# A third pipeline stage in the attention blocks of a hybrid decoder layer

### What does this kernel compute?

```python
# three branches: (window, dilation) = (128, 1), (512, 4), (2048, 16); 128 queries a block
kb, vb = band(ks), band(vs)          # the block's own 128 keys and the 128 before, by stride
logits = einsum('nbqhd,nbkhd->nbhqk', qb, kb) * HD_ATT ** -0.5 + bias
logits = where(valid, logits, -inf)
p, lse = softmax_stats(logits)
o = einsum('nbhqk,nbkhd->nbqhd', p, vb)
# branches are mixed by softmax(lse): the sum of the unnormalised branches over the sum of denominators
```

### What was edited?

K/V slots and K slots go from four to eight. `stage1` is split: `stage1a` loads and transposes Q, `stage1b` does the scores, the exponentials and the product. The loop issues, in one round, the K/V load and `stage1a` of block m, `stage1b` of block m-1, and `stage2` of block m-2; the pipeline is drained once at the end.

```diff
-    kvt = [AY_.get(1032, BF16) for _ in range(4)]
+    kvt = [AY_.get(1032, BF16) for _ in range(8)]
     qt = [AY_.get(512, BF16) for _ in range(2)]
-    KT = [AY_.get(512, BF16) for _ in range(4)]
+    KT = [AY_.get(512, BF16) for _ in range(8)]
...
-        s = cnt["kv"] % 4
+        s = cnt["kv"] % 8
...
-    def stage1(bi, dil, r, m, scur, sprev):
+    def stage1a(bi, dil, r, m):
...
         P.add("dve", f_copy(QTo[qs][64:128, :], psb[tb][64:128, 0:512]), r=["ps%d" % tb], w=["QT%d" % qs])
+        return qs
+
+    def stage1b(info):
+        bi, dil, r, m, scur, sprev, qs = info
         bs_ = cnt["blk"] % 2
...
-    pend = None
+    pendA = None
+    pend2 = None
+    sprev = None
...
         for r in range(dil):
-            sprev = load_kv(bi, dil, r, -1)
             for m in range(min(nblk, enable.get("B_nm", 99))):
+                if m == 0:
+                    sprev = load_kv(bi, dil, r, -1)
                 scur = load_kv(bi, dil, r, m)
-                cur = stage1(bi, dil, r, m, scur, sprev)
-                if pend is not None:
-                    stage2(pend)
-                pend = cur
+                qs = stage1a(bi, dil, r, m)
+                infoA = (bi, dil, r, m, scur, sprev, qs)
+                if pendA is not None:
+                    cur2 = stage1b(pendA)
+                    if pend2 is not None:
+                        stage2(pend2)
+                    pend2 = cur2
+                pendA = infoA
                 sprev = scur
-    if pend is not None:
-        stage2(pend)
+    if pendA is not None:
+        cur2 = stage1b(pendA)
+        if pend2 is not None:
+            stage2(pend2)
+        pend2 = cur2
+    if pend2 is not None:
+        stage2(pend2)
```

### What did one profiled run look like?

One profiled execution on the slowest core, in us unless ns is written; L12 is line 12 of the kernel. 1 busy time (PEld: TensorE's weight loads), 2 busy tenths in 40 slices (PEclk: granted clock), 3 DMA queues, 4 the chain that ended last, 5 costly groups with the idle time before them and its releaser, 6 DMA issues.

```text
span 2525.5 us, 27674 instructions; the slowest of 8 cores (2509.1 to 2525.5 us)
## 1 busy us (share of the span) xinstructions
PE 1412.2 (56%) x7779; PEld 710.2 (28%) x7857; DVE 1278.9 (51%) x2188; ACT 517.0 (20%) x864; POOL 531.3 (21%) x634
## 2 busy tenths in 40 slices
PE   0567788888500035555556132233388898898842
PEld 0444334444200025554430011111133233233210
DVE  0223345665256654454459534444355655655666
ACT  0222223333200017544320011111111011011110
POOL 1332232322011120000003200000032232232267
PEclk9778998999755558666565565666699999999965
DMA  8542222332399912222210311111121221221212
GB/s 148 73 69 61 57 71 86 96 95 88 76 18 17 17 57 76 60 58 60 74 42 21 87 46 50 50 50 48 42 34 17 34 34 18 34 34 17 34 51 83
DMA packets 146461, 138.02 MB, mean 55 GB/s; under 512 B 66740, under 2 KB 107076, under 8 KB 146312
## 3 DMA queue, kind: packets, MB, share of 16 engines
q0 software_dynamic: 81472, 44.97, 19.3%
q1 hardware_dynamic: 64840, 91.27, 11.4%
HBM read 143.31 MB, written 37.66 MB: 72 GB/s over the span
## 4 chain that ended last, share of the span: by engine, by line
PE 43%; DVE 26%; DMA 12%; issue 11%; POOL 4%; ACT 3%; DVEq 1%; POOLq 0%; SPq 0%; ACTq 0%
PE ps L215 39%; DVE arenaY L242 9%; PE ps L219 4%; DVE arenaX L242 3%; DMA arenaY<-QKV 3%; DMA arenaX<-cache 3%; DMA arenaY<-xh 2%; DVE arenaX L256 2%; DVE arenaY L264 2%; POOL arenaY L242 2%; DVE stats L268 2%; DVE arenaY L225 2%; DVE rr L242 2%; DMA w_out_sb<-w_out 1%; DMA arenaX<-w_in 1%
## 5 line engine op out<-in xcount | busy, mean ns | idle before, releaser
L215 PE MATMUL ps<-arenaX 128*128 128x512 bf16 (+3 forms) x2408 | 568.4, 368 | 131.9 <-DVE arenaY L242 117.5
L242 DVE TENSOR_TENSOR arenaY<-arenaY,ps 128x512 f32<-128x512 f32 x544 | 352.3, 685 | 266.8 <-PE ps L215 261.0
L215 PE MATMUL ps<-arenaX,arenaY 128*128 128x512 bf16 (+3 forms) x1843 | 371.5, 364 | 3.3 <-issue 1.8
L215 PEld LDWEIGHTS ps<-arenaX 128*128 128x128 bf16 (+2 forms) x2440 | 203.7, 99 | 494.8 <-issue 351.9
L215 PE MATMUL ps<-arenaY 128*128 128x128 bf16 (+1 forms) x1808 | 188.7, 281 | 218.6 <-DVE arenaY L225 114.4
L226 ACT ACTIVATE arenaY<-ps 128x512 bf16<-128x512 f32 (+6 forms) x296 | 188.8, 640 | 496.9 <-PE ps L219 204.3
L242 POOL TENSOR_TENSOR arenaX<-arenaX 128x512 bf16<-128x512 f32 (+1 forms) x160 | 144.3, 911 | 453.9 <-PE ps L215 321.1
L242 DVE TENSOR_TENSOR arenaY<-arenaY 128x512 f32<-128x512 bf16 (+2 forms) x193 | 107.9, 559 | 254.6 <-ACT arenaY L238 190.2
L215 PEld LDWEIGHTS ps<-arenaY 128*128 128x128 bf16 (+1 forms) x1808 | 166.5, 141 | 245.8 <-issue 245.8
L215 PEld LDWEIGHTS ps<-arenaX,arenaY 128*128 128x128 bf16 x1880 | 186.9, 107 | 173.1 <-issue 29.6
L242 POOL TENSOR_TENSOR arenaY<-arenaY 128x256 bf16<-128x256 f32 (+7 forms) x206 | 126.4, 625 | 400.7 <-DVE arenaY L242 397.4
(11 more groups left out here) (97 smaller groups left out, 1107.6 us busy)
## 6 DMA issues: line engine op xcount, KB each, us to landing
arenaY<-QKV SPq DMA_DIRECT2D x69, 258.0 KB, 2.8
arenaY<-xh POOLq DMA_DIRECT2D x42, 256.0 KB, 4.3
kvp<-arenaY SPq DMA_DIRECT2D x16, 512.0 KB, 3.5
xf<-xo SPq DMA_DIRECT2D x16, 512.0 KB, 3.8
arenaX<-w_up POOLq DMA_DIRECT2D x16, 512.0 KB, 6.7
arenaX<-w_down POOLq DMA_DIRECT2D x16, 512.0 KB, 8.3
y_p<-arenaY SPq DMA_DIRECT2D x16, 512.0 KB, 2.7
arenaX<-w_in POOLq DMA_DIRECT2D x8, 896.0 KB, 32.0
```

The lines of the kernel that those rows point to most:

```text
L215: return lambda e: e.matmul(out, lhsT=lhsT, rhs=rhs, start=start, stop=stop)
L242: return lambda e: e.tensor_tensor(out=out, in0=in0, in1=in1, op=op)
```

### How fast was the old version?

| | before |
|---|---|
| time, median of 3 runs | 2523.38 us (2522.6 to 2632.13) |
| profiled execution: time / span of the slowest core | 2527.0 us / 2525.5 us |
| TensorE matmul busy | 1412.2 us, 56% |
| VectorE busy | 1278.9 us, 51% |
| ScalarE busy | 517.0 us, 20% |
| GpSimd busy | 531.3 us, 21% |
| chain that ended last | TensorE 43%, VectorE 26%, DMA 12%, issue 11% |
| loads out of QKV, in the attention stage | 932 to about 1297 us after the start |

### What was predicted before the run?

Attention blocks were to be bound by their busiest engine plus about 0.9 us of handover. Saving 16 x (0.5 + 2.7 + 3.9) = about 114 us from 2523 gives 2409, with a rising clock 2405 us; range 2365 to 2455.

### What happened to the run time?

New time over old: 0.9374, so faster.

The changed kernel takes 2367.41 us (median of 10 runs) against 2523.36 us: a ratio of 0.9374, 95% interval 0.9364 to 0.9384, so 156 us less. Two of the ten runs after (2427.74 and 2456.15 us) and one of the ten before (2632.13 us) fell into a slower state, with a lower granted clock on one die in the two after, and the ratio leaves them out. The profiled execution after took 2363.54 us, with a span of 2362.0 us on its slowest core (core 1; before it was core 4).

A forecast was written before the change was run, and what follows sets the result against it.

The forecast's parts named there:

- That both waits would go: Attention stage: TensorE's waits for Q copies (90.0 us) and for loads out of QKV (86.1 us) both leave the program order.
- Which engine would be the limit: Attention blocks: the busiest engine remains; ScalarE 4.0 us at dilation 1, TensorE 4.4 and 5.2 at dilations 4 and 16.
- The size: Attention stage: blocks of 4.8, 5.3 and 6.1 us at dilations 1, 4 and 16, saving about 114 us.
- I allow about 0.9 us over the busiest engine: Attention blocks: handover between engines adds about 0.9 us a block to the busiest engine's own time.
- The second term: Attention at dilation 16: TensorE's own work, 5.2 us a block, taken as the busiest engine's time.
- a rising clock: TensorE, busier after the change, gets a higher clock, making 2409 us slightly less: 2405 us.
- The way to slower: Attention: K copies queue behind ScalarE's exponentials, holding both transpose banks over 4 us a block: 2548 us; slower 0.02.

### Why was the prediction right, and what was too large in it?

**The cause.** Each block had two waits that only the order of the work and the number of slots made. The scores waited for the copies of the just transposed Q, which stood on VectorE behind the previous block's products and, from dilation 4 on, its adds: at dilation 1 the loop was scores, exponentials, products, Q copies, next scores; at dilation 16 the copies in turn waited for the transposes behind a load. At dilations 4 and 16 the transposes also waited for K/V loads that could not start until an earlier block's output matmuls released a slot. Of the 90.0 us of waiting for Q copies, 35.6, 36.4 and 18.0 lay at dilations 1, 4 and 16; of the 86.1 us of waiting for loads, 21.4 and 49.2 at dilations 4 and 16, and at dilation 1 little but the very first load. The change took away both, and attention went from 379 to 219 us, the kernel from 2523 to 2367. The chain of waits of the kernel before shows the loop at dilation 16, one block of 9.88 us (start us, length, engine, tile):

```profile
1184.75 3.48 PE ps L215 x31
...
1188.30 2.99 DMA arenaY<-QKV
1191.29 0.14 issue
1191.42 0.60 PE ps L219 x4
...
1192.11 0.61 ACT arenaY L226
1192.71 0.14 issue
1192.85 0.60 PE ps L219 x4
...
1193.54 0.43 DVE arenaY L225
...
1194.06 0.44 DVE arenaY L225
1194.50 0.14 issue
1194.63 3.48 PE ps L215 x31
```

Scores and outputs in one run, then the load that these outputs released, then the transposes with a K copy between them, then the Q copies, then the next scores: nothing in it overlaps. After, the chain over 20 us of such blocks holds no load and no Q copy:

```profile
by line: DVE arenaX L242 30.5%; PE ps L215 30.2%; PE ps L219 15.2%; ACT arenaY L226 11.9%; issue 7.8%; ACT arenaY L238 5.1%
```

It alternates between TensorE, VectorE's adds and ScalarE's K copies, so by itself it does not say which engine sets the pace; the run with doubled Q copies, below, does.

**That both waits would go: right.** The wait before the scores fell from 90.0 to 0.2 us and, on the slowest core, the wait for loads from 86.1 to the first one. Neither part does it alone. Eight slots in the old order gave 2480 us (44 us less): the loads came early, and the wait for Q copies grew to 115.1 us. The split with six slots, which at dilation 16 release no earlier than the four did in the old order, gave 2424 us (100 us less): dilations 1 and 4 ran at 4.3 and 4.4 us a block, dilation 16 at 8.18 us with about 3 us of waiting for loads in each. Both together give 156 us.

**Which engine would be the limit: right at dilation 1, not at 16.** The prediction took the busiest engine of a block as the floor: ScalarE's 4.0 us at dilation 1, and TensorE's 4.4 and 5.2 us at dilations 4 and 16, ahead of VectorE's 4.3, which at dilation 4 is as good as equal. At dilation 1 ScalarE is indeed busy 37.2 of 40 us. At the other two it is VectorE: with the Q copies issued twice, 0.94 us more on VectorE, blocks grew by about 1.05 us at dilations 4 and 16 and not at all at dilation 1. (The 4.3 adds up single durations; in pairs copies, products and adds took 0.94, 1.29 and about 2.0 us, and VectorE's busy time is 4.1 us a block.)

**The size: too small, by two terms.** The gain forecast was 114 us, with blocks of 4.8, 5.3 and 6.1 us; measured are 156 us and 4.27, 4.31 and 4.26. The 2367 us lie only 2 us inside the lower end of the range (2365), so that the range held is in part luck. The first step that failed is "I allow about 0.9 us over the busiest engine". Measured is 0.2 to 0.3: ScalarE is busy 4.0 of the 4.27 us at dilation 1, VectorE 4.1 of 4.31 and 4.26 at the others. TensorE does wait for the others, 58 us in all, but it is the engine with room: with its transposes and scores doubled, a block at dilation 1 still took 4.27 us and at dilation 4 4.4 us. That run also bounds the finding: at dilation 16 its blocks took 4.71 us, with TensorE and VectorE at 4.1 us each, so where two engines were about equally full, what a block took over the busiest one was 0.6 us.

The second term is TensorE's 5.2 us a block at dilation 16, taken as the busiest engine there. It was read at a mean granted clock (the share of the full clock that TensorE was given) of 0.54. Before the change, TensorE stood idle for nearly half of a block, waiting for the loads and then for the copies, and a run of 32 matmuls took 3.57 us, 112 ns each, at the lower of its two clocks (1.2 GHz):

```profile
1194.63 3.57 PE L215 MATMUL ps<-arenaY 128*128 128x128 bf16 x32 [1.20 <-DVE arenaY L225]
```

With the waits gone the granted clock is 1.00 (2.4 GHz), TensorE needs about 3.1 us a block at dilation 16, and VectorE sets the pace. The forecast named a rising clock but gave it 4 us in all; at dilation 16 alone the limit moved from 5.2 to VectorE's 4.1 us, about 18 us over its 16 blocks. By the same rows the allowance made the 48 blocks together about 31 us too long and TensorE's time, at dilations 4 and 16, about 22; the first blocks of each dilation, which take longer, gave about 10 of these back. These shares are estimates from the rows; no run held the clock down by itself. The Trainium skill, "TensorE: Matmul & The Clock Gate", section "Wait — 56ns, not 53.3ns?", gives 106.7 and 55.6 ns from start to start for 128 columns at the two clocks; the trace agrees, with 112 ns in the run of 32 at the low clock and 59 ns in a run of 48 at the high one (2.84 us, in the run with doubled transposes and scores), ends included.

**The way to slower: did not come.** The fear was that K copies, behind the previous block's exponentials on ScalarE, would hold the transpose banks for over 4 us a block. They do hold one, but TensorE waited for them only 13.9 us in the whole stage.

### What carries over to other kernels?

When an engine waits for a copy of what it has just made, issue the stage that needs the copy one round later, and give the buffers that cross the extra round enough slots that loads run a round ahead too: here the slots alone gave 44 us, the split with two slots too few at the widest dilation 100, both 156. Two waits in one loop can cover each other, so a gain is measured with the other gone too: the slots were worth 44 us in the old order and 57 beside the split. And when a change fills TensorE's gaps, take its time for the new limit at the clock that a busy stage gets, and allow a few tenths of a microsecond over the busiest engine: 0.2 to 0.3 us of a 4.3 us block here, 0.6 where two engines were equally full.

### What did the runs show of the hardware?

TensorE work added in the gaps of a stage that VectorE and ScalarE limit was nearly free: 16 more matmuls and 8 to 12 more transposes a block, on 40 to 44, cost 8 us in 2367, with the granted clock at 0.98 to 1.00. Most of it lay at dilation 16, where a block grew from 4.26 to 4.71 us; at dilation 1 it stayed at 4.27.

A wait that came back also came with a lower clock. With six slots the wait for loads returned at dilation 16, the mean granted clock fell from 1.00 to 0.63, and a block lost 3.9 us where the waits for the load shown took 3.1 to 3.3; TensorE's matmuls took 4.7 us a block instead of 3.1.

The matmul busy time of a stretch reads higher when the matmuls come in short runs: runs of 16 read as 66 ns a matmul, a run of 48 as 59, both at a granted clock of 1.00. The Trainium skill, "Perfetto Trace Analysis", section "Identifying the Most-Contended Engine", also calls matmul busy time a poor measure of how close a kernel is to its roofline, but says that pipelined matmuls look smaller in the trace; in these short runs they read about a tenth larger.
